# Unread products of ones on TensorE at four joints between stages of a two-block transformer kernel

## The diff under test

A helper issues `n` products of the matrix of ones with itself, 128 columns each, into a bank of PSUM that nothing reads at that place. It is called with 15 behind the sums of the first half at each of the four joints, and with 38 behind the sums of the second half ahead of the second mixer.

```diff
+def idle_products(K, pe, bank, n):
+
+    for _ in range(n):
+        pe.matmul(K.ps[bank][:, 0:P], K.ones[:, :], K.ones[:, :], start=True, stop=True)
...
@@ out_tensor (two calls: out1, out2)
     x_sum(K, O.T, pe, 0, 0)
     y_sum(K, O.T, pe, 1)
     x_sum(K, O.T, pe, 0, 1)
+    idle_products(K, pe, 5, 15)
...
@@ fast_tail_tensor (two calls: F0, F1)
     x_sum(K, F.T, pe, 0, 0)
     y_sum(K, F.T, pe, 1)
     x_sum(K, F.T, pe, 0, 1)
+    idle_products(K, pe, 2, 15)
...
@@ stage_ffn_1_2, TensorE
                 fast_tail_tensor(K, F1, pe)
                 x_sum(K, F1.T, pe, 1, 0)
                 x_sum(K, F1.T, pe, 1, 1)
+                idle_products(K, pe, 2, 38)
```

## The program it belongs to

```python
def rmsnorm(x, g):
    xf = x.astype(jnp.float32)
    y = xf * lax.rsqrt(jnp.mean(xf * xf, axis=-1, keepdims=True) + EPS)
    return (y * g.astype(jnp.float32)).astype(x.dtype)

def ada_in(x, mod, j, g):
    return rmsnorm(x, g) * (1 + mod[:, 3 * j + 1, None]) + mod[:, 3 * j, None]

def ada_out(x, z, mod, j, g, res_w):
    return x + res_w * mod[:, 3 * j + 2, None] * rmsnorm(z, g)

def swiglu(y, w_in, w_out):
    a, b = jnp.split(y @ w_in, 2, axis=-1)
    return (jax.nn.silu(a) * b) @ w_out
```

## The kernel as it stood

| | before |
|---|---|
| median of 3 runs | 2442.77 us (2438.98 to 2443.35) |
| profiled execution, its own time | 2437.64 us |
| profiled execution, span | 2435.8 us |
| mean granted clock of TensorE | 0.957 |
| TensorE busy | 2293.5 us (94%) |
| VectorE busy | 1039.7 us (43%) |
| ScalarE busy | 484.3 us (20%) |
| GpSimd busy | 686.4 us (28%) |

### Its profile

One profiled execution on the slowest core, in us unless ns is written; L12 is line 12 of the kernel. 1 busy time (PEld: TensorE's weight loads), 2 busy tenths in 40 slices (PEclk: granted clock), 3 DMA queues, 4 the chain that ended last, 5 costly groups with the idle time before them and its releaser, 6 DMA issues. The chain is left out here.

```text
span 2435.8 us, 26592 instructions
## 1 busy us (share of the span) xinstructions
PE 2293.5 (94%) x10463; PEld 1783.7 (73%) x10463; DVE 1039.7 (43%) x1931; ACT 484.3 (20%) x1110; POOL 686.4 (28%) x549
## 2 busy tenths in 40 slices
PE   4899897889999999999989999997999899999998
PEld 2454576667776788888868888885556667888887
DVE  5546386444342663235464322552433513112354
ACT  1201121223342300010130010113132522010002
POOL 0000000000001355565345555540010013555642
PEclk7999697999999999999999999998999999999999
DMA  8632432553341345222324431331121111322230
GB/s 281 209 114 104 123 104 69 173 172 96 96 139 35 104 138 184 93 72 83 106 91 152 158 119 49 95 117 45 35 73 49 57 58 46 104 73 90 72 95 35
DMA packets 255271, 250.14 MB, mean 103 GB/s; under 512 B 19858, under 2 KB 207404, under 8 KB 255020
## 3 DMA queue, kind: packets, MB, share of 16 engines
q1 hardware_dynamic: 254712, 248.30, 32.4%
q10 hardware_dynamic: 436, 0.15, 0.0%
HBM read 243.19 MB, written 4.19 MB: 102 GB/s over the span
## 5 line engine op out<-in xcount | busy, mean ns | idle before, releaser
L1917 POOL TENSOR_TENSOR w_sums<-ring 128x512 f32<-128x512 f32 x66 | 91.0, 1379 | 533.0 <-POOLq L1249 351.6
L1943 POOL TENSOR_TENSOR hidden<-rstd,h_act 128x256 f32<-128x256 f32 x66 | 53.9, 816 | 401.6 <-DVE h_act L2119 401.6
L823 PE MATMUL ps<-h_act,ring 128*128 128x512 f32 (+1 forms) x288 | 129.8, 605 | 9.5 <-PEq L487 8.7
L1802 PE MATMUL ps<-h_sums,w_sums 128*128 128x256 f32 x528 | 128.4, 383 | 6.5 <-DVE h_sums L2055 6.1
L2119 DVE TENSOR_TENSOR h_act<-ps,rstd 128x256 f32<-128x256 f32 x78 | 33.0, 423 | 232.2 <-PE ps L1820 135.6
L1820 PE MATMUL ps<-h_sums,ring 128*128 128x256 f32 x528 | 125.8, 381 | 2.1 <-DVE rstd L2098 1.7
L1814 PE MATMUL ps<-h_sums,w_sums 128*128 128x256 f32 x528 | 125.0, 379 | 1.0 <-DVE rstd L2091 1.0
L1808 PE MATMUL ps<-h_act,ring 128*128 128x256 f32 x528 | 125.7, 381 | 0.0
L1768 PE MATMUL ps<-h_act,ring 128*128 128x256 f32 x528 | 125.2, 381 | 0.0
L1825 PE MATMUL ps<-h_act,w_sums 128*128 128x256 f32 x528 | 124.7, 379 | 0.0
L1776 PE MATMUL ps<-h_act,ring 128*128 128x256 f32 x528 | 124.5, 379 | 0.0
(11 more groups left out here) (443 smaller groups left out, 4444.8 us busy)
## 6 DMA issues: line engine op xcount, KB each, us to landing
ring<-in_ffn_w_in SPq DMA_DIRECT2D x66, 1024.0 KB, 7.7
ring<-in_w_ada SPq DMA_DIRECT2D x12, 2048.0 KB, 8.4
ring<-in_w_mod SPq DMA_DIRECT2D x12, 2048.0 KB, 7.9
ring<-in_w_gate_up SPq DMA_DIRECT2D x22, 1024.0 KB, 8.0
ring<-in_ffn_w_out SPq DMA_DIRECT2D x32, 704.0 KB, 5.8
ring<-in_w_in SPq DMA_DIRECT2D x6, 2048.0 KB, 8.1
ring<-in_ffn_w_out SPq DMA_DIRECT2D x8, 1408.0 KB, 7.0
ring<-in_w_down SPq DMA_DIRECT2D x16, 704.0 KB, 6.1
```

The lines of the kernel that those rows point to most:

```text
L823: last = pe.matmul(K.ps[i % 3][0:rows, :], lhs(w, item, j, k), hl(k), start=(k == 0), stop=(k == KT - 1))
L1802: last = pe.matmul(pb, s2[:, k], F.t2[:, k], start=(k == 0), stop=(k == 3))
L1917: pool.tensor_tensor(s1, a21, a22, ALU.add).then_inc(S["wsum"].sem, 1)
L1943: pool.tensor_tensor(one[:, j], F.gate1[f % 2], F.got21[f % 2], ALU.mult)
```

## Timing with the edit

About level: a run takes 0.32% less time than it did.

| | before | after |
|---|---|---|
| median, same chip | 2438.78 us (2436.61 to 2443.35, 10 runs) | 2431.91 us (2427.29 to 2435.91, 10 runs) |
| profiled execution, its own time | 2437.64 us | 2435.70 us |
| span | 2435.8 us | 2433.4 us |
| mean granted clock | 0.957 | 0.961 |

The ratio is 0.9968, with a 95% interval of 0.9959 to 0.9976: faster by 7.8 us (5.9 to 10.0, taken of 2438.78). Two more measurements of the same change gave 0.9975 (0.9963 to 0.9986) and 0.9975 (0.9965 to 0.9985), 6.1 us each. The profiled execution of before was one of the faster ones and that of after one of the slower, so the two spans show less than the medians.

The account below looks back on a forecast made before the run. TensorE's clock falling in pauses was taken to slow sums on the path; 9.3 + 2.0 + 1.5, some 12.8 us less a little for the second mixer's waits, gave 2430.5 us, 8 in 10 between 2425 and 2437.

Parts of the forecast that it names:

- The cause: At the four joints: TensorE's 3.9 us pause drops its clock to 0.50, so the second half's sums take 6.55 us.
- The products' own price: In the joints' pauses: 0.21 us per product, 3.1 us for 15, 8.0 us for 38.
- the 0.8 foreseen: At each joint: the pause left behind 15 products, 0.8 us, too short for the clock to fall.
- Its way to a slower end: Weights reloaded, 0.19 us per record: 15 take 5.7 us, 38 take 14.4; time near 2446 us; slower at all 0.03.
- 3.1 us for each of three joints: Second-half sums at full clock save half of 6.55 us, less a little: 3.1 us a joint, 9.3 for three.
- 3.5 us ahead of the second mixer: Ahead of the second mixer: 2.0 us from an earlier first product plus 1.5 us for the clock.
- The 2.0 us: Second mixer's first product at 1678.4 for 1680.36, the 38 products ending at 1675.4 and opening the block.
- The half counted for the clock: At the second mixer's start: if the clock holds through a 3.0 us pause, another 3 us saved, counted as 1.5.

## Looking back

### Why the prediction was right in its direction, and where its sum was too large

**The cause.** The gain is TensorE's granted clock. Without the products TensorE pauses 3.9 us at each joint, the clock falls from 1.00 to 0.50, that is from 2.4 to 1.2 GHz, some 2.8 us into the pause at the first joint, and the sums that the next stage hangs on run slow: 5.10 to 6.73 us, 6.05 on the mean of 13 such joints in the traces (those with two products counted in). In these 13 the clock fell 2.0 to 5.0 us behind the pause's start, twice only when the sums were already running, so that more or less of them ran slow. With 15 products the pause is 0.55 us, the clock stays at 1.00, and the sums took 3.72 us at each of the 27 joints in the traces that had them. With 2 products in place of 15 the pause was 3.46 us and the sums were slow again, 5.41 to 6.62 us; with 15 products at two joints alone these two had 3.72 us and the other two 6.16 and 5.10 in the same execution. So at these joints it is the length of the pause that counts, not that something was issued; the kernel with 2 products took 0.9988 (0.9977 to 1.0) of the time before, which alone doesn't rule out some gain from elsewhere. The prediction named this cause, and its forecast of direction holds: 0.9968 (0.9959 to 0.9976), 7.8 us.

The Trainium skill, in "TensorE: Matmul & The Clock Gate", section "What's actually happening", says of this clock that "the default state is throttled, and activity releases the throttle". This case agrees in both directions: unread work on ones kept the clock at 1.00, and without it the clock fell to 0.50.

**The products' own price.** The prediction took 0.21 us for a product, 3.1 us for 15 and 8.0 us for 38. They took 3.51 and 8.65 us, so the 15 still fit into the 3.9 us and left 0.55 us for the 0.8 foreseen. Its way to a slower end, 0.19 us for each record of a product since the weights are loaded anew, did not come: 76 records took 8.65 us, 0.11 us each.

**The term that was too large first: 3.1 us for each of three joints.** It was read from joints whose sums ran slow almost to the end, 6.55 us, and taken for all. The pair of traces gave 2.8 and 2.7 us behind the output projections and 0.9 behind the first feed-forward layer, where the sums had taken only 5.24 us before. Over all profiles a joint's sums saved 1.4 to 3.0 us (5.10 to 6.73 less 3.72), 2.3 us on the mean; three joints are then worth some 7 us and not 9.3. The times can't tell these sizes apart: with 15 products at the two joints behind the output projections alone the kernel was 6.1 us faster (0.9975, 0.9965 to 0.9985), an interval that holds twice 2.3 as well as twice 3.1.

The 0.9 us behind the first feed-forward layer are the pair's chance. There the clock falls again in the four waits for VectorE's operand sums that follow, and comes back sooner or later from execution to execution. Taken up to the next group of records, where the clock is up again, this joint gained only 0.1 us in the pair (34.38 and 34.27), but over all profiles it took 34.4 to 36.6 us without the 15 and 32.8 to 34.3 with them, 2.3 us less on the mean. With products in these waits too it took 32.06 us, and the kernel 0.9959 (0.9947 to 0.9971) of the time before.

**The term that was too large next: 3.5 us ahead of the second mixer.** There all engines enter a new block of the program, and the 38 products stand ahead of it. The prediction gave TensorE's first product in the block 2.0 us earlier, held back by the 38, and added half of another 3 us for a clock that they would hold. The 2.0 us were too much. That product came 24.76 us behind the joint's first sum before and 23.57 in the profile of after, 1.2 us earlier, mostly as the 38 took 8.65 us and not 8.0; over all profiles it came 23.4 to 24.8 us behind that sum with two products or none at this joint, and 23.4 to 24.2 us with the 15 and the 38, 0.7 us earlier on the mean. The half counted for the clock was about right. From that product to the mixer's first transposes, a mark in its early work, it took 20.5 us before; in five profiles with the 38 the clock stayed up once, 17.3 us, and fell at or soon behind that product four times, 19.0 us. With products at this joint alone, 15 and 38, the kernel was 2.0 us faster (0.9992, 0.9983 to 1.0), an interval that still holds 3.5.

The prediction saw that the 38, and not ScalarE, would open the block, but not that the kernel is faster without them. Without the 38 the way from the first product to the transposes took 20.1 and 20.2 us, but the mixer started 1.3 to 2.3 us earlier than with them, as ScalarE opens the block and doesn't wait 1.9 us for TensorE. The two come out even: the transposes stood 40.9 to 43.2 us behind the joint's first sum with the 38, 42.3 on the mean, and 42.0 and 42.3 without. Yet timed on one chip the kernel without the 38 took 2431.42 us, with them 2434.5 us, so the 38 cost about 3 us of the gain. By the profiles most of that lies in the mixer behind the transposes, up to the fourth joint: 302.2 and 302.9 us without the 38, 302.8 to 307.7 with them. In all ten profiles this stretch goes with its time at half clock: 302.2 to 303.1 us where that is 6.8 us, 304.2 at 10.2, 306.0 at 13.7 and 307.7 at 17.1. But a kernel with no product at this joint had 13.7 us too. Why the clock should fall there more with the 38, or whether it does so in more executions, isn't shown.

**Why the time came out close nevertheless.** 2430.5 us was forecast and 2431.91 measured, but the forecast stood on a median of three runs, 2442.77 us, where ten runs gave 2438.78. The forecast gain was 12.3 us and the measured one 7.8; the base was 4 us too high, and the two errors cancelled for the most part. That the time came so close is luck; what the prediction had right is the cause and the direction.

### What to carry to other kernels

A pause of TensorE costs more than itself when the clock falls in it and the work behind it lies on the path. Unread products that filled such a pause and ended just ahead of the awaited operand, 0.55 us here, paid; products that ended 1.9 us behind ScalarE at a point which all engines must reach opened the next block 1.3 to 2.3 us later than it opened without them. Price a joint from all its occurrences, and from more than one execution, not from the longest, since the slow stretch behind the same pause differs from joint to joint and from execution to execution.

### What was not expected of the hardware

The same work took very different times ahead of the first joint: its first sum came 792.0 to 800.1 us from the start in ten profiles, though all kernels issue the same there. It goes with the time at half clock in this stretch, 150.2 us in the shortest and 163.8 in the longest. Ten executions of the changed kernel ran from 2427.29 us, with a mean granted clock of 0.965, to 2435.91 us, with 0.962; a spread as large as the gain, which one pair of traces can't resolve. The Trainium skill, in "TensorE: Matmul & The Clock Gate", section "What's actually happening", says that how many products run at the low clock when a kernel starts is "run-variable". Behind a pause this case shows the like: the sums behind the same pause of 3.9 us took 5.10 to 6.73 us.
